# Index weights, latent norms and lifted index queries in one stage, with four projection blocks between their chains

## The chip, the cores and the metric

The program runs on one core of one Trainium2 chip. The metric is the device time of one execution in microseconds. The core has a matrix engine (TensorE, PE in the profile, with its weight loads as PEld), a vector engine (VectorE, DVE), an activation engine (ScalarE, ACT), a general one (GpSimd, POOL) and SyncE (SP), which issues most transfers. Each engine works through its own queue in order; semaphores join them.

## The reference, cut to what matters

The model is a hybrid first layer, then two further layers with a dense and an expert feed-forward part. Only the front of the first layer matters here: the normed input is multiplied by `w_in`, the result is split, and the sparse attention branch norms its latents, lifts the index queries and scores keys.

```python
xn = rmsnorm(x, norm_g)
p = xn @ w_in
p_shift, g_rwkv, q_down, kv_down, k_idx_raw, w_idx, g_attn = jnp.split(p, IN_SPLITS, axis=-1)
...
c_q = rmsnorm(q_down, q_norm_g)
c_kv = rmsnorm(kv_down, kv_norm_g)
...
q_idx = (c_q @ w_qidx).reshape(B, T, IDX_HEADS, IDX_DIM)
k_idx = layernorm(k_idx_raw, kidx_g, kidx_b).astype(f32)
w_i = w_idx * (IDX_HEADS ** -0.5)
...
logits = jnp.einsum('bqhd,bsd->bqhs', qi.astype(f32), k_idx)
score = jnp.einsum('bqh,bqhs->bqs', wi.astype(f32), jax.nn.relu(logits))
score = jnp.where(causal[None], score, -jnp.inf)
_, idx = lax.top_k(score, topk)
```

There are 1024 tokens and 1024 model columns; `topk` is 256. Everything is float32.

## The kernel before

The program is a row of stages. A `Stage` owns its semaphores and tiles and ends with a barrier of all engines, so nothing of one stage starts before all of the one before has ended. Activations lie transposed: 128 columns of a product are 128 partitions by 1024 tokens.

`w_in` is cut into 25 blocks of 128 columns. One block is 48 matmuls: 8 slices of the contraction, three products each (weights and inputs are split into a rounded high part and a low rest: high by high, high by low, low by high), two halves of 512 tokens. For a block SP loads the raw weights, ACT rounds them into `high`, DVE or POOL subtracts to get `low` (the split), PE multiplies, and ACT evicts the two banks of the sum. Two buffers of each alternate.

The stages around the change, in `first_block`:

- `projections` ("proj") runs blocks 0 to 4: four latent blocks into `down` (two of the query latent, one of the key-value latent, one of the index keys) and one into `small`. DVE splits.
- `index_weights` ("index_w") turns `small` in eight transposes on PE, and ACT copies four rows of each, scaled.
- `channel_norms` ("latent_norms") norms three groups of `down`. A group's chain is: ACT squares, PE sums over channels by matmuls with a column of ones (eight per block, 128 x 1), DVE averages, ACT takes the root, DVE inverts, ACT spreads the result, PE turns it back (eight transposes), DVE multiplies. The third group, the index keys, first has its mean taken off (two matmuls with `heads`, then DVE). PE sums group i + 1 before it turns group i.
- `gemm_t` ("up_index") multiplies two blocks of `w_uq` with the normed query latent into `queries`, and SP stores three normed latents to `spill_down`.
- `projections_and_keys` ("proj_keys") runs the other 20 blocks of `w_in`, and beside them the index scores and the search for the 256th largest score of each row. PE puts six logit units of 24 into each of the first 4 blocks (`EACH = 6`); ACT rectifies them and DVE weighs and adds them to `masks`. Then DVE searches by bisection over the bits of a score: 33 rounds (`COUNTS`), each comparing all scores of six row blocks with a level. In a round DVE compares the two widest row blocks into `equal`, which ACT sums (`tally`), counts the four others itself, and then sets the next level from all six counts. The function `spread` gives which rounds stand in ACT's queue beside which block: none for the first 4 blocks and the last 2, and `33 * (n - 4) // (N - 2 - 4)` of them done before block n between. Within a block ACT rounds the weights of the next block, does the tallies, and then evicts. POOL splits here, and waits until the compares of the second round of the block are issued and done. After the search DVE chooses among equal scores and writes the mask (lines 1453 to 1473).
- `rwkv_operands` ("operands") follows.

```python
    searching = U // EACH
    spread = lambda n: min(COUNTS, max(0, n - searching) * COUNTS // (N - 2 - searching))
...
            pool.wait_ge(compared, WIDE * (spread(n - 1) + 2))
```

## Time and profile before

| | us |
|---|---|
| median of 3 runs | 5425.62 (5424.25 to 5429.18) |
| the profiled execution, its own time | 5434.67 |
| span of the profiled execution, first to last instruction | 5430.6 |
| index_w, latent_norms and up_index, first PE instruction to the next stage's first load | 99.57 to 141.13 |
| proj_keys, first load to the end of the choosing | 141.13 to 421.75 |
| of it the search, first compare to the counts left over | 232.83 to 393.35 |

The page gives shares of the whole span; the stages of the first 422 us have different limits. So the windows view (busy time of each engine in a stretch) says which engine is full in which stage, the timeline gives single instructions with the idle time before them and what ended it, and the waits view adds up who waited for whom. A row's mean of matmuls counts two instructions per float32 matmul: the 64 rows of the token sums are 32 matmuls, the 16 of the lift are 8.

### The profile page before, as it was taken

The page shows a single profiled execution, that of the slowest core. Times are in us where ns is not written, and L with a number is a line of the kernel's source. Part 1 is how long each engine was busy: PE and PEld are TensorE (multiplying, and loading weights), DVE is VectorE, ACT ScalarE, POOL GpSimd, SP SyncE. Part 2 cuts the span into 40 slices and gives each one's busy share as a digit, 9 for nine tenths or more (in the row PEclk, how much of TensorE's full clock was granted, in tenths as well). Part 3 has the DMA queues.
Part 4 walks back from the last instruction along what each step waited for, and adds up shares of the span by engine and source line. Part 5 has one row for each costly group of instructions (what it writes and reads, how often), then busy time and mean ns, then how long its engine had stood idle before and what let it go on. Part 6 is the DMA issues. An engine that isn't in the chain of part 4 may idle for free. (4 is left out here: it accounts for less than half of the span.)

```text
span 5430.6 us, 93957 instructions
## 1 busy us (share of the span) xinstructions
PE 5069.7 (93%) x35964; PEld 4366.6 (80%) x35965; DVE 2684.5 (49%) x4387; ACT 2122.6 (39%) x3341; POOL 382.1 (7%) x613
## 2 busy tenths in 40 slices
PE   7995989999999999999999979999999999999994
PEld 5674977777777788887777769999999999999994
DVE  2497545432844655432175434444444555555444
ACT  2353226432444333332244423333334444444432
POOL 0121100000500100000041010000000000000001
PEclk8997999999999999999999989999999999999997
DMA  2110000211001222452102435454545566565544
GB/s 83 39 67 22 0 22 17 86 66 37 2 20 70 103 72 92 141 165 68 42 9 62 154 112 179 156 167 158 168 157 185 186 199 195 190 197 186 180 161 183
DMA packets 174398, 597.22 MB, mean 110 GB/s; under 512 B 20480, under 2 KB 24464, under 8 KB 173584
## 3 DMA queue, kind: packets, MB, share of 16 engines
q1 hardware_dynamic: 158144, 542.25, 31.0%
q0 software_dynamic: 12368, 38.97, 1.9%
q10 hardware_dynamic: 3712, 13.63, 0.7%
q8 instruction: 114, 1.87, 0.1%
q14 instruction: 60, 0.49, 0.0%
HBM read 525.15 MB, written 69.63 MB: 110 GB/s over the span
## 5 line engine op out<-in xcount | busy, mean ns | idle before, releaser
L3772 DVE TENSOR_TENSOR experts_low<-experts_raw,experts_high 128x1024 fp32r<-128x1024 f32 x678 | 810.5, 1223 | 948.8 <-ACT experts_high L3699 948.6
L3616 PE MATMUL ps<-experts_xs_high,experts_high 128*128 128x256 f32 (+1 forms) x3584 | 1031.1, 288 | 17.8 <-ACT experts_silu L3725 11.6
L3616 PE MATMUL ps<-experts_xs_low,experts_high 128*128 128x256 f32 (+1 forms) x3584 | 1029.7, 287 | 0.0
L3616 PE MATMUL ps<-experts_xs_high,experts_low 128*128 128x256 f32 (+1 forms) x3584 | 1029.6, 287 | 0.0
L3699 ACT ACTIVATE experts_high<-experts_raw 128x1024 fp32r<-128x1024 f32 x678 | 687.9, 1049 | 33.6 <-DMA experts_raw<-experts 33.6
L3616 PEld LDWEIGHTS ps<-experts_xs_high,experts_high 128*128 128x128 f32 x3584 | 674.1, 188 | 29.3 <-issue 20.8
L3616 PEld LDWEIGHTS ps<-experts_xs_low,experts_high 128*128 128x128 f32 x3584 | 674.4, 188 | 8.2
L3616 PEld LDWEIGHTS ps<-experts_xs_high,experts_low 128*128 128x128 f32 x3584 | 674.3, 188 | 0.0
L3608 PE MATMUL ps<-experts_high,experts_hid_high 128*128 128x512 f32 x1120 | 438.5, 392 | 0.0
L3608 PE MATMUL ps<-experts_low,experts_hid_high 128*128 128x512 f32 x1120 | 437.2, 390 | 0.0
L3725 ACT ACTIVATE experts_silu<-ps 128x288 f32<-128x288 f32 (+1 forms) x224 | 89.1, 398 | 760.0 <-PE ps L3616 759.9
L3608 PE MATMUL ps<-experts_high,experts_hid_low 128*128 128x512 f32 x896 | 348.9, 389 | 0.0
L3731 ACT ACTIVATE experts_hid_high<-experts_hid 128x288 fp32r<-128x288 f32 (+1 forms) x224 | 96.6, 431 | 409.2 <-DVE experts_hid L3791 409.2
L3200 PE MATMUL ps<-dense_x_first 128*128 128x512 f32 x1056 | 239.8, 389 | 0.3 <-PE ps L3200 0.3
L3608 PEld LDWEIGHTS ps<-experts_high,experts_hid_high 128*128 128x128 f32 x1120 | 210.5, 188 | 36.1
L3608 PEld LDWEIGHTS ps<-experts_low,experts_hid_high 128*128 128x128 f32 x1120 | 210.2, 188 | 34.9
L3200 PEld LDWEIGHTS ps<-dense_x_first 128*128 128x128 f32 x1056 | 198.2, 188 | 41.8 <-issue 0.7
L3608 PEld LDWEIGHTS ps<-experts_high,experts_hid_low 128*128 128x128 f32 x896 | 168.3, 188 | 36.2
L2393 DVE TENSOR_TENSOR proj_low<-mixT,proj_high 128x1024 fp32r<-128x1024 f32 x36 | 43.9, 1224 | 293.0 <-ACT proj_high L2356 293.0
L3169 PE MATMUL ps<-dense_x_first,dense_w_parts 128*128 128x512 f32 x792 | 183.5, 391 | 2.9 <-DVE dense_w_parts L3343 2.9
L3169 PEld LDWEIGHTS ps<-dense_x_first,dense_w_parts 128*128 128x128 f32 x792 | 148.8, 189 | 34.0 <-DVE dense_w_parts L3343 3.3
L3793 DVE TENSOR_TENSOR experts_hid_low<-experts_hid,experts_hid_high 128x256 fp32r<-128x256 f32 x224 | 95.3, 425 | 111.4 <-ACT experts_hid_high L3731 111.4
(619 smaller groups left out, 9262.6 us busy)
## 6 DMA issues: line engine op xcount, KB each, us to landing
experts_raw<-experts SPq DMA_DIRECT2D x678, 512.0 KB, 4.3
dense_raw<-dense SPq DMA_DIRECT2D x56, 512.0 KB, 4.0
mixT<-w_in SPq DMA_DIRECT2D x36, 512.0 KB, 3.5
y_slot<-mla_blank SPq DMA_DIRECT2D x15, 1152.0 KB, 19.8
mixT<-dense SPq DMA_DIRECT2D x32, 512.0 KB, 3.8
proj_keys_raw<-w_in SPq DMA_DIRECT2D x20, 512.0 KB, 3.5
out_proj_raw<-w_out SPq DMA_DIRECT2D x32, 256.0 KB, 2.8
dense_raw<-hidden SPq DMA_DIRECT2D x32, 256.0 KB, 4.0
```

The source lines that it names most:

```text
L2393: nc.vector.tensor_tensor(low[:, u, :], raw[:, u, :], high[:, u, :].bitcast(F32), ALU.subtract).then_inc(split, 1)
L3169: last = nc.tensor.matmul(bank(p, q, m), w_parts[:, o % 4, w, c], x_part(q, x, k), start=opens and k == 0 and i == 0, stop=k == 3 and i == ...
L3200: last = nc.tensor.matmul(down_bank(r, h), x[:, c], w[:, n], start=f == 0 and i == 0, stop=f == NF - 1 and i == 2)
L3608: last = nc.tensor.matmul(ps[:, 2 + 2 * a + h, :], x, w[:, v, 2, c], start=first and i == 0, stop=last_one and i == len(terms) - 1)
L3616: last = nc.tensor.matmul(ps[:, m, 0:width], w[:, u, m, c], x[:, k, 0:width], start=(k == 0 and i == 0), stop=(k == KD - 1 and i == 2))
L3699: nc.scalar.activation(high[:, v, t, :], raw[:, v % NR, t, :], ACT.Copy).then_inc(rounded, 1)
L3725: nc.scalar.activation(silu[:, u % 2, 0:width], ps[:, 0, 0:width], ACT.Silu).then_inc(silu_done, 1)
L3731: nc.scalar.activation(hid_high[:, u % 2, 0:width], hid[:, u % 2, 0:width], ACT.Copy).then_inc(hid_rounded, 1)
L3772: nc.vector.tensor_tensor(low[:, v, t, :], raw[:, v % NR, t, :], high[:, v, t, :].bitcast(F32), ALU.subtract).then_inc(split, 1)
L3793: last = nc.vector.tensor_tensor(hid_low[:, u % 2, :], hid[:, u % 2, 0:MAIN], hid_high[:, u % 2, 0:MAIN].bitcast(F32), ALU.subtract)
```

## The change

The stages index_w, latent_norms and up_index become one stage, "latents", written out by hand in `latents_and_blocks`. It has their work in another order and with it blocks 5 to 8 of `w_in`, which were the first four of proj_keys. `projections_and_keys` itself is unchanged; it is called with `first` 9 instead of 5 and without its first segment, so N is 16 instead of 20. In the new stage DVE splits the weights, not POOL; raw weights and squares lie in parts of `big` that are free then.

```diff
-                index_weights(core, small, weight)
-                channel_norms(core, "latent_norms", down, [((0, 1), 256, 1e-6, "q_norm_g", None),
-                                                           ((2,), 128, 1e-6, "kv_norm_g", None),
-                                                           ((3,), 64, 1e-5, "kidx_g", "kidx_b")])
-                gemm_t(core, "up_index", d["w_uq"], 2, 2, down, lambda n: queries[:, n, :], first=4,
-                       stores=[(d["spill_down"][:, 0:3, :], down[:, 0:3, :])])
-                projections_and_keys(core, "proj_keys", d["w_in"], 5, xT,
-                                     [(4, ACT.Copy, lambda n: mixT[:, n + 4, :], None), (8, ACT.Copy, lambda n: flat[:, n + 4, :], None),
+                latents_and_blocks(core, "latents", d["w_in"], 5, [mixT[:, n + 4, :] for n in range(4)], xT, small, weight, down,
+                                   [((0, 1), 256, 1e-6, "q_norm_g", None), ((2,), 128, 1e-6, "kv_norm_g", None),
+                                    ((3,), 64, 1e-5, "kidx_g", "kidx_b")],
+                                   d["w_uq"], 4, queries, d["spill_down"][:, 0:3, :], flat[:, 8:12, :], flat[:, 4:6, :])
+                projections_and_keys(core, "proj_keys", d["w_in"], 9, xT,
+                                     [(8, ACT.Copy, lambda n: flat[:, n + 4, :], None),
...
+def latents_and_blocks(core, name, weights, first, dests, xT, small, weight, down, groups, w_up, up_first, queries, spill, squares, raw):
+
+    nc = core.nc
+    st = Stage(core, name)
+    COUNT = 4
+    high = st.sb("high", [P, 2, KD * P], F32R)
+    low = st.sb("low", [P, 2, KD * P], F32R)
+    up = st.sb("up", [P, 2, 2 * P])
+    stat = st.sb("stat", [P, 3, 3, NT])
+    x_high, x_low = xT
+    spread = [squares[:, g[0][0], :].rearrange("p (b n) -> p b n", b=NT) for g in groups]
+    loaded = [st.sem(f"loaded{i}") for i in range(2)]
+    (up_in, index_turned, mean_ready, centred, squared, sums, meansq, rooted, inverse, spreaded, turned, applied, biased,
+     rounded, split, product, psum_free, lifted, kept) = (
+        st.sem(x) for x in ("up_in", "index_turned", "mean_ready", "centred", "squared", "sums", "meansq", "rooted", "inverse", "spread",
+                            "turned", "applied", "biased", "rounded", "split", "product", "psum_free", "lifted", "kept"))
+    TURN_BANKS = (4, 6, 2)
+    UP_BANKS = (4, 6)
+    last_group = groups[2][0][0]
+
+    def two(b):
+        return core.ps[:, b:b + 2, :].rearrange("p a n -> p (a n)")
+
+    with nc.Block(name) as block:
+        @block.sync
+        def _(sp):
+            for n in range(COUNT):
+                if n >= 2:
+                    sp.wait_ge(split, n - 1)
+                sp.dma_start(raw[:, n % 2, :], weights[first + n]).then_inc(loaded[n % 2], 16)
+                if n == 1:
+                    for u in range(2):
+                        sp.dma_start(up[:, u, :], w_up[up_first + u]).then_inc(up_in, 16)
+            sp.wait_ge(applied, 2)
+            sp.dma_start(spill, down[:, 0:3, :]).then_inc(kept, 16)
+            sp.wait_ge(kept, 16)
+
+        @block.tensor
+        def _(pe):
+            def project(n):
+                u = n % 2
+                pe.wait_ge(split, n + 1)
+                if n >= 2:
+                    pe.wait_ge(psum_free, n - 1)
+                if n == 3:
+                    pe.wait_ge(applied, 3)
+                for k in range(KD):
+                    for j, (w, x) in enumerate(((high, x_high), (high, x_low), (low, x_high))):
+                        for h in range(2):
+                            last = nc.tensor.matmul(core.ps[:, 2 * u + h, :], w[:, u, k * P:(k + 1) * P],
+                                                    x[:, k, h * HALF:(h + 1) * HALF],
+                                                    start=(k == 0 and j == 0), stop=(k == KD - 1 and j == 2))
+                last.then_inc(product, 1)
+
+            def sum_tokens(i):
+                blocks = groups[i][0]
+                if i >= 2:
+                    pe.wait_ge(meansq, i - 1)
+                for b in range(NT):
+                    for m, c in enumerate(blocks):
+                        last = nc.tensor.matmul(core.ps[:, 6 + i % 2, b:b + 1], squares[:, c, b * P:(b + 1) * P],
+                                                core.c("ones")[:, 0:1], start=(m == 0), stop=(m == len(blocks) - 1))
+                last.then_inc(sums, 1)
+
+            def turn(i):
+                pe.wait_ge(spreaded, i + 1)
+                for b in range(NT):
+                    last = nc.tensor.transpose(two(TURN_BANKS[i])[:, b * P:(b + 1) * P], spread[i][:, b, :], core.c("eye"))
+                last.then_inc(turned, 1)
+
+            def lift(n):
+                pe.wait_ge(up_in, 32)
+                pe.wait_ge(applied, n + 1)
+                for k in range(2):
+                    for h in range(2):
+                        last = nc.tensor.matmul(core.ps[:, UP_BANKS[n] + h, :], up[:, n, k * P:(k + 1) * P],
+                                                down[:, k, h * HALF:(h + 1) * HALF], start=(k == 0), stop=(k == 1))
+                last.then_inc(lifted, 1)
+
+            for b in range(NT):
+                last = nc.tensor.transpose(core.ps[:, 4 + b // 4, (b % 4) * P:(b % 4 + 1) * P], small[:, b * P:(b + 1) * P], core.c("eye"))
+            last.then_inc(index_turned, 1)
+            for h in range(2):
+                last = nc.tensor.matmul(core.ps[:, 6 + h, :], core.c("heads"), down[:, last_group, h * HALF:(h + 1) * HALF],
+                                        start=True, stop=True)
+            last.then_inc(mean_ready, 1)
+            project(0)
+            pe.wait_ge(squared, 4)
+            for i in range(3):
+                sum_tokens(i)
+            project(1)
+            turn(0)
+            pe.wait_ge(meansq, 3)
+            turn(1)
+            pe.wait_ge(psum_free, 2)
+            turn(2)
+            project(2)
+            lift(0)
+            lift(1)
+            project(3)
+
+        @block.scalar
+        def _(act):
+            def round_block(n):
+                act.wait_ge(loaded[n % 2], 16 * (n // 2 + 1))
+                if n >= 2:
+                    act.wait_ge(product, n - 1)
+                nc.scalar.activation(high[:, n % 2, :], raw[:, n % 2, :], ACT.Copy).then_inc(rounded, 1)
+
+            def evict(n):
+                act.wait_ge(product, n + 1)
+                nc.scalar.activation(dests[n], two(2 * (n % 2)), ACT.Copy).then_inc(psum_free, 1)
+
+            def square(b):
+                nc.scalar.activation(squares[:, b, :], down[:, b, :], ACT.Square).then_inc(squared, 1)
+
+            act.wait_ge(index_turned, 1)
+            for b in range(NT):
+                o = (b % 4) * P + 64
+                nc.scalar.activation(weight[:, b, :], core.ps[:, 4 + b // 4, o:o + IDX_HEADS], ACT.Copy, scale=IDX_HEADS ** -0.5)
+            round_block(0)
+            for g in groups[:2]:
+                for b in g[0]:
+                    square(b)
+            act.wait_ge(centred, 1)
+            square(last_group)
+            round_block(1)
+            evict(0)
+            round_block(2)
+            for i in range(3):
+                act.wait_ge(meansq, i + 1)
+                nc.scalar.activation(stat[:, 1, i, :], stat[:, 0, i, :], ACT.Sqrt).then_inc(rooted, 1)
+            for i in range(3):
+                act.wait_ge(inverse, i + 1)
+                nc.scalar.activation(spread[i], stat[:, 2, i, :].unsqueeze(2).to_broadcast([P, NT, P]), ACT.Copy).then_inc(spreaded, 1)
+            evict(1)
+            round_block(3)
+            evict(2)
+            for n in range(2):
+                act.wait_ge(lifted, n + 1)
+                nc.scalar.activation(queries[:, n, :], two(UP_BANKS[n]), ACT.Copy)
+            evict(3)
+
+        @block.vector
+        def _(dve):
+            def split_block(n):
+                dve.wait_ge(rounded, n + 1)
+                nc.vector.tensor_tensor(low[:, n % 2, :], raw[:, n % 2, :], high[:, n % 2, :].bitcast(F32), ALU.subtract).then_inc(split, 1)
+
+            def average(i):
+                g = groups[i]
+                dve.wait_ge(sums, i + 1)
+                both = 2 if g[4] else 1
+                nc.vector.tensor_scalar(stat[:, 0, i, :], core.ps[:, 6 + i % 2, 0:NT], 1.0 / (both * g[1]), g[2],
+                                        ALU.mult, ALU.add).then_inc(meansq, 1)
+
+            def invert(i):
+                dve.wait_ge(rooted, i + 1)
+                nc.vector.reciprocal(stat[:, 2, i, :], stat[:, 1, i, :]).then_inc(inverse, 1)
+
+            def apply(i):
+                g = groups[i]
+                dve.wait_ge(turned, i + 1)
+                if g[4]:
+                    dve.wait_ge(centred, 1)
+                for m, b in enumerate(g[0]):
+                    last = nc.vector.scalar_tensor_tensor(down[:, b, :], down[:, b, :], core.v(g[3], m), two(TURN_BANKS[i]),
+                                                          ALU.mult, ALU.mult)
+                if g[4]:
+                    last.then_inc(biased, 1)
+                    dve.wait_ge(biased, 1)
+                    last = nc.vector.tensor_scalar(down[:, g[0][0], :], down[:, g[0][0], :], core.v(g[4], 0), None, ALU.add)
+                last.then_inc(applied, 1)
+
+            dve.wait_ge(mean_ready, 1)
+            nc.vector.scalar_tensor_tensor(down[:, last_group, :], two(6), -1.0 / 64, down[:, last_group, :],
+                                           ALU.mult, ALU.add).then_inc(centred, 1)
+            split_block(0)
+            split_block(1)
+            split_block(2)
+            for i in range(3):
+                average(i)
+            for i in range(3):
+                invert(i)
+            for i in range(3):
+                apply(i)
+            split_block(3)
+    st.end()
```

The order shows it on TensorE first. Before, from the index transposes to the first block of proj_keys (`cst,small` are the transposes, `128x1` the token sums, `cst,latent_norms_sq 128x128` the turns, `up_index_w` the lift):

```order
L4032 MATMUL ps<-cst,small 128x128 x8
L1176 MATMUL ps<-mixT,cst 128x512 x2
L1164 MATMUL ps<-cst,latent_norms_sq 128x1 x24
L1171 MATMUL ps<-cst,latent_norms_sq 128x128 x8
L1164 MATMUL ps<-cst,latent_norms_sq 128x1 x8
L1171 MATMUL ps<-cst,latent_norms_sq 128x128 x16
L308 MATMUL ps<-mixT,up_index_w 128x512 x8
L1344 MATMUL ps<-xT_high,proj_keys_high 128x512 x2
```

All of these stand ahead of any block of proj_keys, in three stages. After the change, the same place on TensorE (the three `latents` rows open a block of 48 matmuls; its other rows are left out):

```order
L1167 MATMUL ps<-cst,small 128x128 x8
L1170 MATMUL ps<-mixT,cst 128x512 x2
L1136 MATMUL ps<-xT_high,latents_high 128x512 x2
...
L1147 MATMUL ps<-cst,big 128x1 x32
...
L1154 MATMUL ps<-cst,big 128x128 x24
...
L1162 MATMUL ps<-mixT,latents_up 128x512 x8
...
L1387 MATMUL ps<-xT_high,proj_keys_high 128x512 x2
```

One block now stands at each place left out: ahead of the sums, between sums and turns, between turns and lift, and behind the lift. On VectorE, before, the norms (`ps,mixT` takes the mean off, `stat` rows average and invert, `vec` rows multiply):

```order
L1202 SCALAR_TENSOR_TENSOR mixT<-ps,mixT 128x1024
L1209 TENSOR_SCALAR latent_norms_stat<-ps 128x8
L1212 RECIPROCAL latent_norms_stat<-latent_norms_stat 128x8
...
L1220 SCALAR_TENSOR_TENSOR mixT<-mixT,vec,ps 128x1024 x2
...
L1224 TENSOR_SCALAR mixT<-mixT,vec 128x1024
```

After the change (`latents_low` rows are the splits of the four blocks):

```order
L1262 SCALAR_TENSOR_TENSOR mixT<-ps,mixT 128x1024
L1234 TENSOR_TENSOR latents_low<-big,latents_high 128x1024 x3
L1240 TENSOR_SCALAR latents_stat<-ps 128x8 x3
L1245 RECIPROCAL latents_stat<-latents_stat 128x8 x3
L1253 SCALAR_TENSOR_TENSOR mixT<-mixT,vec,ps 128x1024 x4
L1258 TENSOR_SCALAR mixT<-mixT,vec 128x1024
L1234 TENSOR_TENSOR latents_low<-big,latents_high 128x1024
```

The splits stand in the same queue as the norms now, three behind the centring and one behind the last multiplication. The third place is ACT's queue in the search of proj_keys. Before, from the first rounding beside which rounds stand to the second (each pair of `1024` and `896` is one round; `ps` is the eviction):

```order
L1357 ACTIVATE proj_keys_high<-proj_keys_raw 128x1024
L1371 ACTIVATE big,proj_keys_count<-big 128x1024
L1371 ACTIVATE big,proj_keys_count<-big 128x896
L1371 ACTIVATE big,proj_keys_count<-big 128x1024
L1371 ACTIVATE big,proj_keys_count<-big 128x896
L1387 ACTIVATE big<-ps 128x1024
```

After the change, the same place:

```order
L1400 ACTIVATE proj_keys_high<-proj_keys_raw 128x1024
L1414 ACTIVATE big,proj_keys_count<-big 128x1024
L1414 ACTIVATE big,proj_keys_count<-big 128x896
L1414 ACTIVATE big,proj_keys_count<-big 128x1024
L1414 ACTIVATE big,proj_keys_count<-big 128x896
L1414 ACTIVATE big,proj_keys_count<-big 128x1024
L1414 ACTIVATE big,proj_keys_count<-big 128x896
L1430 ACTIVATE big<-ps 128x1024
```

Beside each of the 14 blocks in the search stood two or three rounds; beside each of the 10 that are left stand three or four. The rounds are 33 as before.

## Rows read from the trace of the kernel before

**Rows 1.** The page, part 1: busy time, share, instructions of each engine.

```profile
PE 5069.7 (93%) x35964; PEld 4366.6 (80%) x35965; DVE 2684.5 (49%) x4387; ACT 2122.6 (39%) x3341; POOL 382.1 (7%) x613
```

**Rows 2.** Windows: length, busy PE, PEld, DVE, ACT, POOL (x), PEclk, DMA.

```profile
99.57:141.13 41.56, 33.32 (x116) 24.46 (x116) 8.11 (x12) 10.48 (x20) 0.00 (x0) 0.63 0.11 45
141.13:232.83 91.70, 84.69 (x276) 49.07 (x277) 27.86 (x31) 26.96 (x33) 11.80 (x5) 0.94 0.12 41
232.83:393.35 160.52, 156.15 (x685) 128.01 (x684) 151.69 (x395) 97.12 (x163) 33.63 (x14) 1.00 0.18 60
393.35:421.75 28.40, 18.41 (x82) 14.91 (x80) 28.09 (x31) 3.04 (x3) 2.74 (x1) 0.88 0.14 56
```

**Rows 3.** Timeline of PE, three stages: start, us, line, tiles [idle before <-releaser].

```profile
99.57 1.07 PE L4032 MATMUL ps<-cst,small 128*128 128x128 f32 x8 [1.81 <-PEq L117]
102.22 3.75 PE L1176 MATMUL ps<-mixT,cst 128*128 128x512 f32 x4 [1.58 <-PEq L117]
105.76 10.24 PE L1164 MATMUL ps<-cst,latent_norms_sq 128*128 128x1 f32 x48
...
129.67 9.70 PE L308 MATMUL ps<-mixT,up_index_w 128*128 128x512 f32 x16 [4.89 <-DMA up_index_w<-w_uq]
```

**Rows 4.** Timeline of DVE, ACT and SP, the same stages and the next's start.

```profile
106.01 1.22 DVE L1202 SCALAR_TENSOR_TENSOR mixT<-ps,mixT 128x1024 f32<-128x1024 f32 x1 [26.65 <-PE ps L1176]
...
139.41 1.02 ACT L319 ACTIVATE big<-ps 128x1024 f32<-128x1024 f32 x1 [2.41 <-PE ps L308]
...
141.13 31.54 SPq L1319 DMA_DIRECT2D proj_keys_raw<-w_in  x5
...
144.60 1.06 ACT L1357 ACTIVATE proj_keys_high<-proj_keys_raw 128x1024 fp32r<-128x1024 f32 x1 [4.17 <-DMA proj_keys_raw<-w_in]
```

**Rows 5.** Timeline of DVE: the compares of the last two rounds, the left-over counts.

```profile
384.31 1.35 DVE L1428 TENSOR_SCALAR big<-masks,proj_keys_level 128x1024 f32<-128x1024 f32 x2
...
388.63 0.17 DVE L1442 TENSOR_SCALAR proj_keys_over<-proj_keys_count 128x6 int32<-128x6 f32 x1
388.83 0.17 DVE L1444 SCALAR_TENSOR_TENSOR proj_keys_level<-proj_keys_over,proj_keys_level 128x6 int32<-128x6 int32 x1
389.03 1.35 DVE L1428 TENSOR_SCALAR big<-masks,proj_keys_level 128x1024 f32<-128x1024 f32 x2
...
393.35 0.17 DVE L1447 TENSOR_SCALAR proj_keys_left<-proj_keys_count 128x6 f32<-128x6 f32 x1
```

**Rows 6.** Waits in the search: us in total, times, longest us.

```profile
ACT big L1387 <- PE ps L1344: 13.2, 6, 3.6
...
DVE proj_keys_over L1442 <- ACT big L1371: 5.6, 5, 1.5
...
PE ps L1344 <- POOL proj_keys_low L1404: 4.4, 4, 1.4
```

**Rows 7.** Windows of the first blocks of proj and proj_keys (columns of rows 2).

```profile
40.39:46.08 5.69, 5.69 (x14) 4.43 (x15) 1.08 (x1) 0.00 (x0) 0.00 (x0) 0.50 0.59 187
...
148.14:152.28 4.14, 4.14 (x8) 2.32 (x8) 0.00 (x0) 0.00 (x0) 2.27 (x1) 0.54 0.60 170
```

**Rows 8.** Timeline of PE in later layers: token sums, turns between blocks.

```profile
1232.40 1.84 PE L2339 MATMUL ps<-cst,mixT 128*128 128x1 f32 x16
...
1237.38 1.04 PE L2329 MATMUL ps<-first_xT_high,proj_high 128*128 128x512 f32 x2
...
2683.17 1.91 PE L2346 MATMUL ps<-cst,mixT 128*128 128x128 f32 x16
```

**Rows 9.** Timeline: evictions of blocks; a compare alone, and one beside POOL.

```profile
54.39 1.03 ACT L411 ACTIVATE mixT<-ps 128x1024 f32 x1 [14.17 <-PE ps L382]
...
163.00 0.49 DVE L1418 TENSOR_SCALAR masks<-big,index_weight 128x512 f32<-128x512 f32 x1 [1.61 <-ACT big L1364]
...
394.41 2.74 POOL L1404 TENSOR_TENSOR proj_keys_low<-proj_keys_raw,proj_keys_high 128x1024 fp32r<-128x1024 f32 x1 [6.17 <-ACT proj_keys_high L1357]
...
394.88 2.55 DVE L1453 TENSOR_SCALAR big<-masks,proj_keys_level 128x512 f32<-128x512 f32 x1
...
400.92 1.03 ACT L1387 ACTIVATE mixT<-ps 128x1024 f32<-128x1024 f32 x1 [6.58 <-PE ps L1344]
...
411.80 1.02 ACT L1387 ACTIVATE mixT<-ps 128x1024 f32<-128x1024 f32 x1 [9.85 <-PE ps L1344]
```

More of the change, by code:

```diff
@@ L1157, in sum_tokens @@
             def sum_tokens(i):
-                g = groups[i]
-                pe.wait_ge(squared, sum(len(y[0]) for y in groups[:i + 1]))
+                blocks = groups[i][0]
                 if i >= 2:
@@ L1162, in sum_tokens @@
                 for b in range(NT):
-                    for m, c in enumerate(g[0]):
-                        last = nc.tensor.matmul(core.ps[:, i % 2, b:b + 1], sq[:, c, b * P:(b + 1) * P],
-                                                core.c("ones")[:, 0:1], start=(m == 0), stop=(m == len(g[0]) - 1))
+                    for m, c in enumerate(blocks):
+                        last = nc.tensor.matmul(core.ps[:, 6 + i % 2, b:b + 1], squares[:, c, b * P:(b + 1) * P],
+                                                core.c("ones")[:, 0:1], start=(m == 0), stop=(m == len(blocks) - 1))
                 last.then_inc(sums, 1)
@@ L1170, in turn @@
                 for b in range(NT):
-                    last = nc.tensor.transpose(two(2 + 2 * i)[:, b * P:(b + 1) * P], spread[i][:, b, :], core.c("eye"))
+                    last = nc.tensor.transpose(two(TURN_BANKS[i])[:, b * P:(b + 1) * P], spread[i][:, b, :], core.c("eye"))
                 last.then_inc(turned, 1)
-            for i, g in centred:
-                for h in range(2):
-                    last = nc.tensor.matmul(core.ps[:, 6 + h, :], core.c("heads"), halves(x[:, g[0][0], :], h), start=True, stop=True)
-                last.then_inc(mean_ready, 1)
@@ L1178, in _ @@
-            for i in range(len(groups)):
-                sum_tokens(i)
-                if i >= 1:
-                    turn(i - 1)
-            turn(len(groups) - 1)
+            def lift(n):
[6 more added lines that the diff above has]
+                last.then_inc(lifted, 1)
@@ L1184, in _ @@
+            pe.wait_ge(squared, 4)
+            for i in range(3):
+                sum_tokens(i)
+            project(1)
[8 more added lines that the diff above has]
+            project(3)
         @block.scalar
         def _(act):
-            for i, g in enumerate(groups):
-                if g[4]:
-                    act.wait_ge(centred_done, 1)
-                for b in g[0]:
-                    nc.scalar.activation(sq[:, b, :], x[:, b, :], ACT.Square).then_inc(squared, 1)
@@ L1191, in _ @@
-            for i, g in enumerate(groups):
+            def round_block(n):
[8 more added lines that the diff above has]
+                nc.scalar.activation(squares[:, b, :], down[:, b, :], ACT.Square).then_inc(squared, 1)
@@ L4020, in first_block @@
     return xT
-def index_weights(core, small, weight):
-    nc = core.nc
-    st = Stage(core, "index_w")
-    turned = st.sem("turned")
-    with nc.Block("index_w") as block:
-        @block.tensor
-        def _(pe):
-            for b in range(NT):
-                last = nc.tensor.transpose(core.ps[:, b // 4, (b % 4) * P:(b % 4 + 1) * P], small[:, b * P:(b + 1) * P], core.c("eye"))
-            last.then_inc(turned, 1)
-        @block.scalar
-        def _(act):
-            act.wait_ge(turned, 1)
-            for b in range(NT):
-                o = (b % 4) * P + 64
-                nc.scalar.activation(weight[:, b, :], core.ps[:, b // 4, o:o + IDX_HEADS], ACT.Copy, scale=IDX_HEADS ** -0.5)
-    st.end()
 def blocks_of(w, cols=P):
```

68 lines of the change are left out of this document (removed).

## The prediction

> **What bounds the kernel now.** I read the page's busy table first: TensorE is busy 93% of the span [rows 1]. That is an average over many stages; the change lives in the first 422 us, so the next view is the table of windows over that stretch [rows 2]. It shows four different limits. From 99.57 to 141.13 us three short stages run as chains: 41.6 us, PE at a mean clock of 0.63, DVE and ACT mostly idle. From 141.13 to 232.83 us PE does four projection blocks mixed with the index logits and is the bound (84.7 of 91.7 us). From 232.83 to 393.35 us the search for the 256th largest score runs beside 14 blocks: PE is busy 156.2 of 160.5 us and DVE 151.7, so both look like a bound. From 393.35 to 421.75 us DVE chooses alone (28.1 of 28.4 us); PE's last eviction was at 411.80 [rows 9].
>
> What the reader must settle is who paces the third stretch, because the change takes four blocks out of it. The timeline of VectorE gives one search round from compare to compare: 384.31 to 389.03, 4.72 us, with the next instruction always starting where the last ended [rows 5]. Thirty-three rounds are 155.8 us. The waits view over the search gives the rest: DVE waited for ACT's tallies 5 times, 5.6 us together, and ACT itself waited 13.2 us for PE's products [rows 6]. So the search is a DVE chain of 155.8 us whatever PE does, and PE adds about 5 us to it. The 14 blocks take 14 x 10.88 = 152.3 us (two evictions, 400.92 and 411.80, are 10.88 apart [rows 9]): two chains of nearly equal length run side by side.
>
> **The change part by part.** (1) *The new stage.* I walk PE's order from the same start, 99.57. Eight index transposes, 1.07 us [rows 3]: 100.6. The mean of the key block, four rows, 3.75 us [rows 3]: 104.4. Then DVE centres (1.22 [rows 4]) and only after it splits block 0, a like pass over 128x1024 that I also take at 1.22: 106.9. The raw load is hidden under this: in proj_keys the first rounding began 3.5 us after SP's issue [rows 4], here at about 103.0, done 104.1; if it were 3 us later it would show one for one. Block 0 ran 14.0 us in the stage before, starting at clock 0.50 (40.39 to the eviction at 54.39 [rows 7, 9]); proj_keys started with only some 4 us at 0.54 [rows 7]. I take 13.2, between 10.9 (all full) and 14.0: 120.1. The 64 rows of the token sums come next. In the trace they took 10.24 us for 48 at the low clock, 0.213 each [rows 3]; the same form between two full-clock blocks took 1.84 us for 16, 0.115 each [rows 8]. So 7.4 to 13.6 us. They begin behind a full-clock block and are twice as many as there, where the clock fell soon after (1.04 us for two matmuls at 1237.38 [rows 8]); I take 9.5: 129.6. Block 1, at first at the low clock: 10.9 to 14.0, taken 12.0: 141.6. Its roots and spreads lie under it. The 24 turns: 1.91 us for 16 at the full clock [rows 8], so 2.9, and twice that at the other level; the third turn waits for block 1's eviction, about 1.2 us, which the first two cover. Taken 3.4: 145.0. Block 2: 10.9, 155.9. DVE's applies end near 149 and block 3's split at 150, under block 2. The lift, 16 rows, took 9.70 us [rows 3] at a mean clock that I read as mixed (0.63 over the whole stretch); 7.4 taken, 9.7 the upper end: 163.3. Block 3: 174.2. Its eviction 1.2: 175.4, and SP's first load of proj_keys 0.7 us later, as now (139.41 plus 1.02 to 141.13 [rows 4]): 176.1. The two barriers that go away and the w_uq load are already out of this walk. New stage 76.5 us against 41.56: **+35 us**. With every term at its lower end (mean at half, 1.9 less; block 0 2.3; sums 2.1; block 1 1.1; turns 0.5; lift 0.6 less) it is +26; at the upper ends (0.8, 4.1, 2.0, 2.4, 2.3 more, and 3.1 each if blocks 2 and 3 too start low) it is +53.
>
> (2) *What proj_keys loses.* N falls from 20 to 16, the four blocks with logits (84.7 us of PE) stay four, the last two stay behind the search, and the 33 rounds are spread over 10 blocks instead of 14. DVE's 155.8 us stay. What goes is DVE's 5.6 us behind PE [rows 6], less up to half a microsecond where ACT's table load for Silu sits between two tallies: **-5 us**, between -5.6 and 0. PE now has 109 us of work under 156 and idles. The choosing behind the search (28.4 us) is DVE alone and stays; blocks 14 and 15 end under it, as blocks 18 and 19 do.
>
> (3) *Edits at nothing.* ACT's squares, roots and evictions move unchanged. The spill of three latents leaves SP at about 147 and has 25 us of blocks over it. POOL loses four splits. In the one place of rows 9 where a POOL split ran under a DVE compare, 128x512 took 2.55 us at 394.88 against 0.49 at 163.00. That place (the split of the last block) stays, and the others are held back until the compares of a round are done. The Trainium skill, "SBUF — State Buffer", on the shared port pair, says that VectorE and GpSimd take it as an exclusive lock and the other blocks; the trace agrees with 2.06 us at that place. By that rule alone four fewer splits could give back up to 4 x 2.06 = 8 us, and the sum would be +22; the rounds are 4.72 us with the splits in place, so the +30 below takes nothing for it.
>
> The sum is +35 - 5 = **+30 us**. The profiled execution took 5434.67 us (span 5430.6), so it would be 5464.7; the median of the runs is 5425.62, 9 us lower, and the difference carries over: **5455.6 us**, 0.55% slower. A change under 0.2% could not be told from none in this kernel.
>
> **The rivals.**
> (a) *The blocks fill idle PE time and really leave proj_keys: faster.* For it: PE is busy 156.2 of 160.5 us in the search, and ACT waits 13.2 us for its products [rows 2, 6]. Then the search would shrink by 4 x 10.88 = 43.5 us, and the sum is 35 - 43.5 = -8.5: 5417. It needs rounds of (160.5 - 43.5)/33 = 3.5 us; it begins to win where the search is 35 us shorter, at 125.5 us or 3.8 us a round. Against it: DVE is busy 151.7 of 160.5 us, and a round that nobody delays takes 4.72 [rows 2, 5]. 3%. The Trainium skill, "Perfetto Trace Analysis", Optimization Strategies, gives keeping the matmul engine as highly used as possible as the general goal, and says to optimize the engines on the critical path that it waits for; by the first half alone this rival would be the forecast, while the rows here speak for the second half, since the engine waited for in the search is DVE.
> (b) *No change.* The four blocks are 43.5 us of PE and the stage they go into lasted 41.6; if sums, turns, lift and mean all ran without holding PE and block 0 started at once, the stage would take about 45.5 us and the sum would be 45.5 - 41.6 - 5 = -1 us: 5425. Against it: they are PE's own instructions, some 20 us even at the full clock. That the moved blocks weren't gone from proj_keys is excluded by the order. 2%.
> (c) *PE becomes the bound again through its clock: slower still.* In the search PE would idle some 4.7 us between blocks; so far it waited 4 times there, at most 1.4 us [rows 6], so the trace does not show this. Where PE had sat idle ahead of a stage, its first block began at 0.50 and still ended after 14.0 us [rows 7, 9]; such a block still fits under its 3.3 rounds (15.6 us), with no cost. Only a clock that stays low through whole blocks (at most twice 10.88, 21.8 us) would pace the rounds: nine blocks by 21.8 - 15.6 is 56 us, less some 8 us that a product now lies ahead of its eviction, so 48 on top of the 30: 5504. 5%.
>
> **How the numbers follow.** My forecast, slower by 26 - 5 = 21 to 53 - 2 = 51 us, has 90%; (a) 3%, (b) 2%, (c) 5%. The range for 8 in 10 runs from +20 (all terms of the stage at their lower ends, 26 - 5.6; runs of one kernel also lie up to 1.4 us under their median) to +44 (sums, block 1, turns and lift at the low clock, 30 + 4 + 2 + 2.4 + 2.3 and the 3 us of the wait row staying): 5445 to 5470. Cases (a) and (c) are left out. Faster 0.03 from (a), same 0.02 from (b), slower 0.95 from the forecast and (c).
>
> **What would show it.** The new stage from its index transposes to SP's next load: 76 us, with project 0 to 3 ending near 120, 142, 156 and 174. The time from the first compare to the count left over: 155 to 156 us, and no waits of DVE for ACT. PE waiting for POOL's split between the blocks of the search, some 47 us of PE idle in all. The choosing unchanged at 28 us. Wrong I am if rounds get shorter than 4.7 us, if the stage takes under 55 us, or if the granted clock in the search stays at 0.5 through a block.

## The result and the profile after

| | before | after |
|---|---|---|
| median, us (4 runs each) | 5427.4 (5424.25 to 5433.53) | 5461.28 (5458.49 to 5468.16) |
| the profiled execution, own time | 5434.67 | 5463.0 |
| its span | 5430.6 | 5458.7 |

The ratio is 1.0062, 95% interval 1.005 to 1.0074: 33.9 us slower between the medians, 28.3 between the two profiled executions. The page gives PE the same 93% as before [rows 1], with 10 us more of it:

```profile
PE 5079.8 (93%) x35964; PEld 4371.1 (80%) x35965; DVE 2690.9 (49%) x4391; ACT 2122.6 (39%) x3341; POOL 373.4 (7%) x609
```

The windows of the four stretches answer to [rows 2]: new stage, blocks with logits, search, choosing (columns as there).

```profile
97.78:173.40 75.62, 69.65 (x308) 55.47 (x308) 12.53 (x16) 17.94 (x28) 0.00 (x0) 0.91 0.14 53
173.40:269.17 95.77, 88.74 (x276) 51.01 (x277) 27.86 (x30) 26.95 (x33) 11.81 (x5) 0.91 0.11 39
269.17:424.24 155.07, 127.90 (x513) 102.20 (x512) 151.71 (x395) 89.51 (x155) 23.72 (x10) 0.92 0.13 48
424.24:452.60 28.36, 14.12 (x61) 11.02 (x60) 28.05 (x31) 3.03 (x3) 2.72 (x1) 0.82 0.14 57
```

Against [rows 2] the new stage is 34.1 us longer (75.62 against 41.56), the blocks with logits 4.1 longer (95.77 against 91.70), the search 5.5 shorter (155.07 against 160.52) and the choosing the same. The stage began 1.8 us earlier in this execution, and the 5 ms behind the choosing, which have the same code, were 2.8 us shorter. So 34.1 + 4.1 - 5.5 - 1.8 - 2.8 = 28.1, the difference of the spans. In the search PE is busy 28 us less and DVE exactly as long as before: the search kept all but 5.5 us of its length while its matrix engine was given time off.

The timeline of TensorE in the new stage, the first matmuls of each part, and the first of proj_keys (columns of rows 3; L1136 is a moved block):

```profile
97.78 1.07 PE L1167 MATMUL ps<-cst,small 128*128 128x128 f32 x8 [1.80 <-PEq L117]
98.68 1.88 PE L1170 MATMUL ps<-mixT,cst 128*128 128x512 f32 x4
...
104.67 1.22 PE L1136 MATMUL ps<-xT_high,latents_high 128*128 128x512 f32 x2 [4.11 <-DVE latents_low L1234]
...
117.17 9.73 PE L1147 MATMUL ps<-cst,big 128*128 128x1 f32 x64
126.77 1.20 PE L1136 MATMUL ps<-xT_high,latents_high 128*128 128x512 f32 x2
...
140.10 2.78 PE L1154 MATMUL ps<-cst,big 128*128 128x128 f32 x24
142.64 0.71 PE L1136 MATMUL ps<-xT_high,latents_high 128*128 128x512 f32 x2
...
153.62 7.03 PE L1162 MATMUL ps<-mixT,latents_up 128*128 128x512 f32 x16
160.09 1.03 PE L1136 MATMUL ps<-xT_high,latents_high 128*128 128x512 f32 x2
...
180.43 1.22 PE L1387 MATMUL ps<-xT_high,proj_keys_high 128*128 128x512 f32 x2 [8.89 <-POOL proj_keys_low L1447]
```

From 104.67 on no row of the stage has idle time ahead of it: PE goes from chain to block without a gap until the stage ends, and the clock rises to 0.91 from 0.63. All of that is as wished, and the stage is nearly as long as the work that was put into it: PE is busy 69.65 of its 75.62 us.

The timeline of the other engines at the stage's two ends (columns as before):

```profile
97.73 0.80 SPq L1116 DMA_DIRECT2D big<-w_in  x2
...
100.60 1.23 DVE L1262 SCALAR_TENSOR_TENSOR mixT<-ps,mixT 128x1024 f32<-128x1024 f32 x1 [23.03 <-PE ps L1170]
...
102.31 1.06 ACT L1194 ACTIVATE latents_high<-big 128x1024 fp32r<-128x1024 f32 x1 [2.78 <-DMA big<-w_in]
...
103.39 1.23 DVE L1234 TENSOR_TENSOR latents_low<-big,latents_high 128x1024 fp32r<-128x1024 f32 x1 [1.56 <-ACT latents_high L1194]
...
171.58 1.02 ACT L1198 ACTIVATE mixT<-ps 128x1024 f32<-128x1024 f32 x1 [9.87 <-PE ps L1136]
...
173.40 9.66 SPq L1362 DMA_DIRECT2D proj_keys_raw<-w_in  x4
```

And the waits in the search (columns of rows 6):

```profile
ACT big L1414 <- DVE big L1471: 62.7, 31, 2.6
...
PE ps L1387 <- POOL proj_keys_low L1447: 27.2, 9, 7.7
...
ACT big L1430 <- PE ps L1387: 1.9, 1, 1.9
```

DVE no longer has a row of waiting for ACT. ACT had waited for DVE's compares in the kernel before too:

```profile
ACT big L1371 <- DVE big L1428: 43.9, 24, 2.6
```

Now it does so 31 times, 62.7 us. PE waits for POOL's split, which is itself held until DVE's compares are done (POOL waited 141.0 us for them, in 10 blocks).

### The profile page after: what moved, and what is told of

Same layout as the page of the kernel before. It is cut to its first block and busy times, and to the rows that moved or that the text cites. A ratio compares the mean times of both kernels' runs of the same rounds, so it can differ in the third digit from the quotient of the medians.

```text
span 5458.7 us, 93901 instructions
## 1 busy us (share of the span) xinstructions
PE 5079.8 (93%) x35964; PEld 4371.1 (80%) x35965; DVE 2690.9 (49%) x4391; ACT 2122.6 (39%) x3341; POOL 373.4 (7%) x609
```

## The experiments

In each table row below, "stage" is from the index transposes to SP's first load of proj_keys, "logits" from there to the first compare, "search" to the left-over counts, and "tail" from there to the next stage's first DVE instruction. All are profile times of one execution.

| | stage | logits | search | tail | ratio to before |
|---|---|---|---|---|---|
| before | 41.56 | 91.70 | 160.52 | 29.24 | |
| after | 75.62 | 95.77 | 155.07 | 29.23 | 1.0062 |
| e1_sixteen | 41.56 | 91.82 | 155.08 | 29.27 | not comparable |
| e2_no_blocks | 32.13 | 91.20 | 155.05 | 29.21 | not comparable |
| e3_rounds_before | 37.47 | 91.44 | 150.10 | 29.36 | one run |
| e4_rounds_after | 74.10 | 93.77 | 114.22 | 29.26 | one run |
| e5_fused_only | 27.38 | 93.54 | 160.36 | 29.27 | 0.9974 (0.9965 to 0.9983) |
| e6_wide3_after | 76.16 | 91.34 | 152.40 | 29.35 | 1.0061 (1.0047 to 1.0074) |
| e7_wide3_before | 37.37 | 91.40 | 169.89 | 29.36 | 1.0012 (1.0003 to 1.0022) |
| e8_fused_wide3_tail3 | 29.04 | 93.84 | 154.83 | 33.58 | 0.9981 (0.9972 to 0.999) |
| e9_fused_gate1 | 29.02 | 93.62 | 157.66 | 29.26 | 0.9972 (0.9962 to 0.9983) |
| e10_one_block | 43.71 | 93.66 | 155.87 | 29.25 | 1.0006 (0.9996 to 1.0015) |

### What four blocks are worth in the search: e1_sixteen

The theory is that DVE paces the search; rival (a) that each block taken out of proj_keys shortens it. The kernel before, without the four blocks anywhere:

```diff
-                projections_and_keys(core, "proj_keys", d["w_in"], 5, xT,
-                                     [(4, ACT.Copy, lambda n: mixT[:, n + 4, :], None), (8, ACT.Copy, lambda n: flat[:, n + 4, :], None),
+                projections_and_keys(core, "proj_keys", d["w_in"], 9, xT,
+                                     [(8, ACT.Copy, lambda n: flat[:, n + 4, :], None),
```

> The kernel before with blocks 5 to 8 of w_in left out altogether: the three stages index_w, latent_norms and up_index stay as they were, proj_keys runs the other 16 blocks. It does one half of the change alone. Theory (DVE's 33 rounds pace the search): the search takes 155 us instead of 160.5, the rest stays, and the total is 5 us under the kernel before (5427 to 5422). Rival (a) (PE's blocks pace it): the search takes 117 us and the total is 43 us less, 5384.

The search took 155.08 us, after's time to a hundredth. Its window:

```profile
232.84:387.92 155.08, 124.80 (x508) 99.69 (x507) 151.72 (x394) 89.50 (x155) 23.65 (x10) 0.93 0.14 48
```

43.5 us of matmuls left out bought 5.44 us. Rival (a) falls, in a kernel whose front is untouched (its three stages took 41.56 us again). The total (6008 us) can't be read as a price: with four blocks missing the values behind them change, and the expert stage then loads more weights, as its row on the page shows (846 splits; the kernel before has 678).

```profile
L3772 DVE TENSOR_TENSOR experts_low<-experts_raw,experts_high 128x1024 fp32r<-128x1024 f32 x846 | 1011.6, 1223 | 1180.7 <-ACT experts_high L3699 1180.7
```

### What the blocks cost in the stage: e2_no_blocks

The kernel after, with the four blocks left out of the new stage (their loads, roundings, splits, matmuls and evictions), so they are computed nowhere; totals are not comparable for the same reason.

```diff
-            project(0)
             pe.wait_ge(squared, 4)
             for i in range(3):
                 sum_tokens(i)
-            project(1)
             turn(0)
...
-            project(2)
             lift(0)
             lift(1)
-            project(3)
...
```

> The changed kernel with the four blocks left out of the new stage (nobody computes blocks 5 to 8; the rest of the stage keeps its order). Theory (a block costs the stage nearly its whole PE time): the stage goes from 75.6 us to 36 to 43 us: 48 us of blocks go, some 10 us come back because sums, turns and lift then run at the low clock and the roots and spreads lie open. The total is 33 to 40 us under the changed kernel. Rival (the blocks lie in gaps that the chains leave open anyway): the stage stays above 55 us.

The stage took 32.13 us, less than the 36 to 43 expected, so the blocks cost 75.62 - 32.13 = 43.5 us, and 4 x 10.88 is 43.5: on balance nothing of them was hidden. Why is in the window of that stage:

```profile
99.33:131.46 32.13, 25.80 (x116) 20.02 (x116) 7.71 (x12) 9.91 (x20) 0.00 (x0) 0.79 0.15 58
```

PE is idle 32.13 - 25.80 = 6.3 us in it (8.2 us in the kernel before, 41.56 - 33.32 [rows 2]). A block could fill that at most. The chain's own matmuls got shorter among blocks; here sums, turns and lift were

```profile
104.88 11.55 PE L1142 MATMUL ps<-cst,big 128*128 128x1 f32 x64 [2.77 <-ACT big L1191]
...
117.88 4.36 PE L1149 MATMUL ps<-cst,big 128*128 128x128 f32 x24 [1.46 <-ACT big L1207]
...
122.51 7.11 PE L1157 MATMUL ps<-mixT,latents_up 128*128 128x512 f32 x16 [0.26 <-DVE mixT L1235]
```

against 9.73, 2.78 and 7.03 in after. But the four blocks ran 12.5, 13.3, 11.0 and 11.5 us there (start of one to start of what follows, the last to its eviction), 4.8 more than 4 x 10.88, mostly since the first two began at the low clock. What the chains' matmuls gained by the blocks (3.5 us), the blocks lost again. The waits balanced too: the blocks filled the chains' 2.77, 1.46 and 0.26 us, and in after PE waits 4.11 us for the split of block 0 instead, so it is idle 6.0 us there (75.62 - 69.65).

### Two chains of equal length: e3_rounds_before and e4_rounds_after

Both kernels with 23 rounds of the search instead of 33. The ten lowest bits of the level are not searched, so the mask is coarser.

```diff
-    WIDE, COUNTS = 2, 33
+    WIDE, COUNTS = 2, 23
...
-                for n, k in enumerate(range(30, -1, -1)):
+                for n, k in enumerate(range(30, 9, -1)):
...
```

> The kernel before with 23 search rounds instead of 33 (the last ten bits of the level are left out, so the mask is coarser). Theory (in the kernel before PE's 14 blocks are a chain of 152.3 us right beside DVE's): ten rounds are 47 us of DVE, but the search goes only from 160.5 to 152 to 157 us, paced by PE, with DVE waiting for ACT. Rival (DVE alone paces it): the search takes 113 us.

> The changed kernel with 23 search rounds instead of 33 (the last ten bits of the level are left out, so the mask is coarser). Theory (behind 10 blocks DVE paces the search and PE has some 45 us to spare): the search goes from 155.1 us to 109 to 116 us, where PE's 10 blocks (109 us) meet DVE's 23 rounds (109 us). Rival (something else than the rounds, the gate of POOL or the low clock between blocks, holds each block at 15.6 us): the search stays above 140 us.

Ten rounds are 47.2 us of DVE. Before loses only 10.4 of them (to 150.10 us, 2 under the range expected), after 40.9. The windows of the search, before with 23 rounds and then after with 23:

```profile
227.05:377.15 150.10, 150.10 (x664) 124.32 (x663) 106.61 (x275) 75.14 (x121) 33.74 (x14) 1.00 0.19 64
```

```profile
266.53:380.75 114.22, 111.93 (x492) 92.06 (x491) 105.52 (x275) 68.68 (x115) 24.05 (x10) 1.00 0.19 65
```

In the first PE is busy for all of 150.10 us; DVE waits for ACT 41.6 us, and ACT stands behind PE's products:

```profile
DVE proj_keys_over L1442 <- ACT big L1371: 41.6, 13, 6.5
...
ACT big L1387 <- PE ps L1344: 38.6, 8, 6.9
ACT mixT L1387 <- PE ps L1344: 22.8, 6, 6.4
```

So the kernel before runs a PE chain of 150 us beside a DVE chain of 155, and shortening either alone moves its search by 5 or 10 us. Four blocks fewer make the PE chain about 112 us (111.93 busy in the second window); DVE's stays.

### Which half of the change costs: e5_fused_only and e10_one_block

One stage for index weights, norms and lift, and no block moved: proj_keys has its 20 blocks, and PE, ACT and DVE take the chains as `channel_norms` did (PE sums group i + 1 ahead of turn i).

```diff
-            project(0)
-            pe.wait_ge(squared, 4)
             for i in range(3):
                 sum_tokens(i)
-            project(1)
-            turn(0)
-            pe.wait_ge(meansq, 3)
-            turn(1)
-            pe.wait_ge(psum_free, 2)
+                if i >= 1:
+                    turn(i - 1)
             turn(2)
-            project(2)
             lift(0)
             lift(1)
-            project(3)
...
```

> The three stages in one, but no block moved: proj_keys keeps its 20 blocks, the order of the chains in the new stage is that of the kernel before. Theory (the fusion itself saves the barriers, the w_uq load and low-clock time; the loss came from the blocks): the stage takes 30 to 36 us instead of 41.6, the search stays at 160.5, the total is 5 to 10 us under the kernel before, a ratio of 0.998 to 0.999. Rival (the blocks were needed to cover the chains): the stage stays at 38 to 42 us and the total within 2 us.

Ratio 0.9974 (0.9965 to 0.9983), 14.8 us faster than the kernel before between medians, more than the 5 to 10 expected: it beats both kernels. Its PE timeline shows from where:

```profile
98.91 1.07 PE L1163 MATMUL ps<-cst,small 128*128 128x128 f32 x8 [1.81 <-PEq L117]
99.81 1.88 PE L1166 MATMUL ps<-mixT,cst 128*128 128x512 f32 x4
102.57 6.29 PE L1143 MATMUL ps<-cst,big 128*128 128x1 f32 x48 [0.88 <-ACT big L1190]
...
117.41 7.03 PE L1158 MATMUL ps<-mixT,latents_up 128*128 128x512 f32 x16
```

Against [rows 3] the wait for the `w_uq` load (4.9 us) and the one ahead of the mean (1.6) are gone, and mean, sums and lift ran 1.9, 4.0 and 2.7 us shorter: 15.1 us together, and the stage is 14.2 shorter. The search is the old one (160.36). Not all of the 14.2 is the fusion: in e3 and e7 the three old stages took 37.4 us, 4 less than in before's profile, with the mean at 1.96 and the 48 rows of sums at 8.4 us. The interval of the ratio is the surer measure, 9 to 19 us. And the gain is that of the fusion with the chains in their old order; in after's order and without blocks the stage took 32.13 us (e2), 4.75 more. So the change is a gain from the fusion and a larger loss from the blocks.

One block in the new stage (block 5, ahead of the sums) and 19 in proj_keys:

```diff
             for i in range(3):
                 sum_tokens(i)
-            project(1)
             turn(0)
             pe.wait_ge(meansq, 3)
             turn(1)
-            pe.wait_ge(psum_free, 2)
             turn(2)
-            project(2)
             lift(0)
             lift(1)
-            project(3)
...
-                projections_and_keys(core, "proj_keys", d["w_in"], 9, xT,
-                                     [(8, ACT.Copy, lambda n: flat[:, n + 4, :], None),
+                projections_and_keys(core, "proj_keys", d["w_in"], 6, xT,
+                                     [(3, ACT.Copy, lambda n: mixT[:, n + 5, :], None), (8, ACT.Copy, lambda n: flat[:, n + 4, :], None),
```

> The changed kernel with one block (block 5) in the new stage, ahead of the token sums, and 19 blocks in proj_keys. Theory (a block costs the stage its PE time wherever it stands, and one block less is already enough to free the search): the stage takes 41 to 46 us (32.1 without a block), the search 155.1 us, the total 5 us under to 2 us over the kernel before. Rival (the first block hides in the chains' waits): the stage stays under 37 us and the total is 10 us or more under the kernel before.

The stage is 43.71 us, 11.6 more than without a block (32.13). The search is 155.87: already the first block taken out all but takes PE off DVE's path (DVE waits for ACT once, 0.9 us), and the other three buy 0.8 us more. Against e5 the block costs 16.3 us in the stage (some 5 of it because this kernel keeps after's order of the chains, as e2 has it) for 4.5 in the search. The total, 1.0006 (0.9996 to 1.0015), is no measurable change from before.

### Can DVE's chain be shortened? e6, e7, e8

If DVE paces the rounds, PE's free time should be spendable by giving ACT one of DVE's four counts. Three wide row blocks for ACT, the third compared into `keysT`:

```diff
+    third = lambda r, w: equal[:, r, 0:w] if r < 2 else keysT[:, 0:w]
...
-    WIDE, COUNTS = 2, 33
+    WIDE, COUNTS = 3, 33
...
```

> The changed kernel with a third row block's compare handed to ACT for summing (768 columns; its equal tile lies in the index keys, which are used up by then). Theory (DVE paces the rounds, ACT has 2.6 us a round to spare): a round goes from 4.72 to 4.2 to 4.4 us, the search from 155.1 to 139 to 146 us, the total 9 to 16 us under the changed kernel, some 5448. Rival (the rounds hang on ACT's tallies): a round takes 5.2 us or more, the search 170 us.

> The kernel before with the same third row block on ACT. Theory (behind 14 blocks PE takes over as soon as the rounds get shorter; 23 rounds already stopped at 150.1 us): the search goes from 160.5 to 150 to 155 us and no further, the total 5 to 10 us under the kernel before, with DVE waiting. Rival (DVE alone): 139 to 146 us, 15 to 20 us under.

Both missed. Undisturbed rounds of e6 do fall, from 4.72 to 4.32 us, but others last some 4.5 to 6.6, and the search is 152.40. The waits show whom DVE meets instead, in e6 and then in e7:

```profile
DVE proj_keys_over L1486 <- ACT mixT L1415: 6.7, 9, 2.3
```

```profile
DVE proj_keys_over L1443 <- ACT mixT L1372: 22.0, 11, 5.8
...
PE ps L1345 <- POOL proj_keys_low L1405: 10.4, 4, 4.0
```

In e6 DVE waits 0.3 us where an eviction and a rounding (2 us) stand between two tallies, some 0.8 where ACT also stores a block, and 2.3 once beside ACT's table load (1.28 us): there ACT has no room for a third tally. Beyond these 6.7 us the rounds of e6 lose some 3.5 to POOL: ten of them last about 4.67, with one short operation of DVE stretched by 0.35 us beside the split (its rows stand under the rivals below). In e7 that ACT also waits for PE's products 6 times, 18.6 us (once, 1.9 us, in e6), splits come late in turn and PE waits: 169.89 us, slower than before.

The same on the fused stage, with three blocks behind the search:

```diff
-    spread = lambda n: min(COUNTS, max(0, n - searching) * COUNTS // (N - 2 - searching))
+    spread = lambda n: min(COUNTS, max(0, n - searching) * COUNTS // (N - 3 - searching))
```

> Fused stage without blocks, proj_keys with 20 blocks, the third row block on ACT, and three blocks instead of two behind the search, so that 13 blocks (141.4 us of PE) stand beside 33 shorter rounds (139 to 146 us). Theory: stage 30 to 36 us, search 142 to 150 us, the stretch behind the search 29 to 33 us because the last block then ends about with the choosing; the total 17 to 26 us under the kernel before, a ratio of 0.995 to 0.997. Rival (the two chains, coupled at every block, give the gain back): search above 155 us, the total no more than 10 us under.

Search and tail together are 188.4 us against 189.6 in e5, as the third block makes the tail PE's (33.58 us). 0.9981 (0.9972 to 0.999) is not better than e5. Missed as well: the search was to take 142 to 150 us and took 154.83, and the total is 9.2 us under before, within the 10 that the rival gave.

### The split's gate: e9_fused_gate1

In the fused stage's kernel, POOL's split waits for one round of compares instead of two:

```diff
-            pool.wait_ge(compared, WIDE * (spread(n - 1) + 2))
+            pool.wait_ge(compared, WIDE * (spread(n - 1) + 1))
```

> The fused stage without blocks (the version that was under both), and in proj_keys POOL's split is held back only until the compares of the block's first round instead of the second, so a split is ready 4.7 us earlier. Theory (what DVE loses in the search, 5.3 us of 160.4, is PE starting late behind the split): the search takes 155 to 158 us, the total 2 to 5 us under the fused version, a ratio of 0.9965 to 0.9975 to the kernel before. Rival (POOL's split now meets the compares of a round and takes more than it gives): rounds of over 5.2 us wherever a split runs, search 160 us or more.

The search fell to 157.66 us from 160.36, with DVE waiting for ACT 2.1 us in 2 rather than 5.2 in 5 in e5; PE is then busy for all of it. In the total the 2 to 5 us expected don't show: the ratio, 0.9972 (0.9962 to 0.9983), can't be told from e5's 0.9974.

## Why the prediction was right, and where it was not

5455.6 was predicted, 5461.28 measured, within 5445 to 5470. From one profiled execution to the other the sum was +30 and came out at +28.3; the rest of the gap is the executions' place among the runs (before's lay 7.3 us over its median, after's 1.7; the prediction let before's distance carry over). That 28.3 lies so near 30 is in part luck: 4.1 us in the logits that the sum did not have met 4.6 us less in stretches whose code is the same (1.8 ahead of the stage, 2.8 behind the choosing).

**The stage: +35 predicted, +34.1 measured.** Held as a sum; its terms less so. The mean of the keys took 1.88, not 3.75: its price came from before's profile, where these matmuls ran at a granted clock of 0.50 behind a barrier (behind the same barrier they ran at 1.00 and took 1.96 in e3). The step "the raw load is hidden" failed: ACT began to round 4.6 us after SP's issue, not 3.5, DVE sat 1.56 us waiting for it behind the centring, and the split followed at 103.39. By luck these two errors nearly cancelled, and block 0 began 6.9 us into the stage (7.3 predicted). After that: block 0 12.5 (13.2), sums 9.6 (9.5), block 1 13.3 (12.0, it began at the low clock and kept it until about 131), turns 2.5 (3.4), block 2 11.0 (10.9), lift 6.5 (7.4), block 3 11.5 (10.9).

**Logits: a term that the sum did not have.** I costed nothing between the stage and the first compare; that stretch was 4.1 us longer. The first matmuls of proj_keys ran at 0.50, the lower of the two levels (1.2 GHz), for 12 us:

```profile
180.43:192.40 11.97, 11.97 (x23) 6.70 (x24) 1.04 (x2) 0.98 (x2) 2.27 (x1) 0.50 0.24 88
```

Before, some 4 us did [rows 7]; 8 us more at half the rate are the 4 us. In every profile the stretch goes by the length of this low start: 91.2 to 91.8 us where it is some 4 us, 93.5 to 93.8 where it is 8 to 9, 95.8 in after. That it is the change's doing is not settled. The four kernels with three stages all have the short one, but so have e2 and e6, and e6 has the same front as after; the other six with the new stage have a longer one.

**The search: -5 predicted, -5.45 measured.** The mechanism stood: undisturbed rounds of 4.72 us in both kernels, and DVE's waits for ACT gone. PE's idle time was 27 us, not 47: nine blocks began after a wait, several at the low clock, and so used up what I had down as idle. One of them in after's timeline:

```profile
330.55 0.61 PE L1387 MATMUL ps<-xT_high,proj_keys_low 128*128 128x512 f32 x2
338.85 1.22 PE L1387 MATMUL ps<-xT_high,proj_keys_high 128*128 128x512 f32 x2 [7.69 <-POOL proj_keys_low L1447]
...
342.43 1.05 PE L1387 MATMUL ps<-xT_low,proj_keys_high 128*128 128x512 f32 x2
343.28 0.66 PE L1387 MATMUL ps<-xT_high,proj_keys_low 128*128 128x512 f32 x2
...
351.48 0.61 PE L1387 MATMUL ps<-xT_high,proj_keys_low 128*128 128x512 f32 x2
```

Pairs take 1.05 us until 343.28 and 0.62 behind it; the block still ends inside its rounds.

**The rivals.** (a) fell with e1: 5.44 us, not 43.5. The half of the rule in the Trainium skill, "Perfetto Trace Analysis", Optimization Strategies, on a highly used matmul engine would have spoken for the change; the trace agrees with the other half, on what the critical path waits for: in after's search that is DVE, and ten of its rounds fewer took 40.9 us off (e4). (b) fell with e2: the 43.5 us of the blocks came on top of the chains, as PE had 6.3 us of idle time to give. (c) fell: behind a wait of 7.69 us the clock is down, but for some 4.4 us and not through the whole block. The Trainium skill, "SBUF — State Buffer", on the shared port pair, has VectorE and GpSimd take it as an exclusive lock; by that rule alone four splits fewer could have given back an estimated 8 us. I took nothing for the four splits, and that held: undisturbed rounds are 4.72 us with 14 splits and with 10, and in after all rounds on a bit of the level, the ten beside a split too, last 4.72 or 4.73. What fits such a lock is in e6: an operation of DVE on 128x6, 0.17 us alone [rows 5], took 0.52 beside POOL's split and ended with it (in after the splits end ahead of these operations):

```profile
331.48 2.36 POOL L1448 TENSOR_TENSOR proj_keys_low<-proj_keys_raw,proj_keys_high 128x1024 fp32r<-128x1024 f32 x1 [15.50 <-DVE mixT L1472]
...
333.34 0.52 DVE L1486 TENSOR_SCALAR proj_keys_over<-proj_keys_count 128x6 int32<-128x6 f32 x1
```

## What to carry to other kernels

Before work is moved into a thin stage, count that stage's idle time on the engine that the work needs: here PE was idle 8 us of 41.6, so four blocks of 10.9 us had to lengthen it. Then ask what the stage that they leave gets back: beside a second chain of nearly equal length it gets back only the time by which it outlasts that other chain, here 5 us of 43. A change that bundles two edits is worth taking apart, since here the fusion alone, with the chains in their old order, was 14.8 us faster, while fusion and blocks together were 33.9 us slower.

## What had not been expected of the hardware

The same three stages of the kernel before took 41.56 us in two profiles (before, e1) and 37.4 in two (e3, e7), with the mean of the index keys at 3.75 us in before and 1.96 in e3: the granted clock behind the same barrier (0.50 there, 1.00 here) differs from one execution to another. The low start of proj_keys lasted some 4 us before [rows 7] and 12 in after, though PE had been idle alike ahead of it: 8.8 us before (from 139.37, where the lift of [rows 3] ends, to 148.14) and 8.9 after. What sets that length stays open, and with it 4 us of after's profile.
